# The first feed-forward split over the token halves: 256 tokens between the slots of the last two expert tiles, 256 after them

## The diff under test

While tiles 2 and 3 are gathered, tokens 0 to 255 (tiles 0 and 1, finished by slot 12 of tile 2) get their whole first feed-forward. Its 1584 matmuls of 256 columns are cut into 68 units: 44 blocks of the first product, and three units (8, 8 and 6 of the 22 pieces) for each of the 8 blocks of the second. A unit goes behind an expert slot every 3.2 slots, from slot 30 of tile 2 (`UNIT_TICK`). Each unit has a load by SP (up to 512 KB), a rounding by ScalarE three slots ahead, a subtraction by VectorE two slots ahead; VectorE takes the block's result two slots later. The loops of TensorE and ScalarE over these two tiles are written out by slot; the steps that bring tile t-1 back move to slots 1 to 12; the 16 routing pieces for tile 3 go three at a time behind each 8th slot of tile 2, since their buffers are used by the feed-forward's. The stage `ffn1` then runs for tokens 256 to 511 alone: the same 1584 matmuls at 256 columns, the same loads, with four weight slots in place of two in its first product.

```diff
-def gemm(nc, tag, w, kt, operands, nblocks, evacuation, norm=None, early=None, following=None):
+def gemm(nc, tag, w, kt, operands, nblocks, evacuation, norm=None, early=None, following=None, width=T, slots=SLOT):
...
-                sp.dma_start(raw[:, 1], source(1)).then_inc(w_in[1], 16)
+                for n in range(1, slots):
+                    sp.dma_start(raw[:, n], source(n)).then_inc(w_in[n], 16)
...
-                nc.vector.tensor_tensor(w_lo[:, n % SLOT], raw[:, n % SLOT], w_hi[:, n % SLOT].bitcast(F32),
+                nc.vector.tensor_tensor(w_lo[:, n % slots], raw[:, n % slots], w_hi[:, n % slots].bitcast(F32),
                                         ALU.subtract).then_inc(parted, 1)
...
+HALF = T // 2
+TICK_TURN, TICK_ADD, TICK_SQUARE, TICK_SUM, TICK_ROOT, TICK_SCALE = 1, 4, 5, 8, 10, 12
+TICK_EXPS = (15, 39)
+TICK_X_SQUARE, TICK_X_LOW, TICK_X_SUM, TICK_X_ROOT, TICK_X_INVERT = 14, 17, 18, 20, 22
+UNITS1 = [(0, n, 0, KD) for n in range(2 * KF)] + [(1, n, k, min(KD, KF - k)) for n in range(KD) for k in range(0, KF, KD)]
+UNIT_TICK = [30 + 16 * j // 5 + (2 if j >= 2 * KF else 0) for j in range(len(UNITS1))]
+UNIT_AT = {tick: (j,) for j, tick in enumerate(UNIT_TICK)}
+HIGH_AT = {tick - 3: (j,) for j, tick in enumerate(UNIT_TICK)}
+LOW_AT = {tick - 2: (j,) for j, tick in enumerate(UNIT_TICK)}
+LAST_UNIT = [j for j, (table, _, first, count) in enumerate(UNITS1) if first + count == (KF if table else KD)]
+TAKE_AT = {UNIT_TICK[j] + 2: (n,) for n, j in enumerate(LAST_UNIT)}
+SILU_AT = {UNIT_TICK[2 * m] + 2: (m,) for m in range(KF)}
...
+        f_rstd = rstd[:, 0:HALF]
...
+            sp.wait_ge(f_summed, 1)
+            for j, (_, _, _, count) in enumerate(UNITS1):
+                if j >= SLOT:
+                    sp.wait_ge(f_parted, j - SLOT + 1)
+                sp.dma_start(f_raw[:, j % SLOT, 0:count], unit_source(j)).then_inc(f_in[j % SLOT], 16)
...
+            def sum_slot(t, at):
+                b = at % GROUPS
+                pe.wait_ge(diagonals, t * SLOTS + at + 1)
+                pe.wait_ge(uv_in[b], (t * ROUNDS + at // GROUPS + 1) * 16)
+                for half in range(2):
+                    mm = nc.tensor.matmul(total[:, t % 2, half], diag[:, b], v[b][:, half * T:(half + 1) * T], start=False, stop=False)
+                mm.then_inc(used, 1)
...
+            def ffn_unit(j):
+                table, block, first, count = UNITS1[j]
+                n = block + table * 2 * KF
+                if j == 0:
+                    pe.wait_ge(copied, TT - 1)
+                pe.wait_ge(f_parted, j + 1)
+                if first == 0 and n >= 2:
+                    pe.wait_ge(f_free, n - 1)
+                blocks = KF if table else KD
+                for k in range(first, first + count):
+                    if table:
+                        if n == 2 * KF:
+                            pe.wait_ge(f_own, 3 * k + 3)
+                        x_high, x_low = a_hi[k], a_lo[k]
+                    else:
+                        if j == 0:
+                            pe.wait_ge(f_x_parted, k + 1)
+                        x_high, x_low = f_x_hi[:, k], f_x_lo[:, k]
+                    high, low = f_hi[:, j % SLOT, k - first], f_lo[:, j % SLOT, k - first]
+                    nc.tensor.matmul(ffn_bank(n), high, x_high, start=(k == 0), stop=False)
+                    nc.tensor.matmul(ffn_bank(n), high, x_low, start=False, stop=False)
+                    mm = nc.tensor.matmul(ffn_bank(n), low, x_high, start=False, stop=(k == blocks - 1))
+                mm.then_inc(f_used, 1)
...
-                else:
+                elif t == 1:
...
+                else:
+                    for at in range(SLOTS):
+                        sum_slot(t, at)
+                        if at == TICK_TURN:
+                            if t + 1 < TT:
+                                pe.wait_ge(copied, t + 1)
+                            else:
+                                pe.wait_ge(f_rooted, 1)
+                            turn_back(t - 1)
+                        if at == TICK_SUM:
+                            sum_back(t - 1)
+                        if t == 2 and at == TICK_X_SUM:
+                            sum_ffn_squares()
+                        if unit := UNIT_AT.get((t - 2) * SLOTS + at):
+                            ffn_unit(*unit)
...
+            def gelu_slot(t, at):
+                b, g = at % GROUPS, t * SLOTS + at
+                col = slice(b, b + 1)
+                act.wait_ge(dots, g + 1)
+                nc.scalar.activation(act_[:, col], dot[:, col], ACT.Gelu).then_inc(gelus, 1)
+                act.wait_ge(gelus, g + 1)
+                nc.scalar.activation(scale_[:, col], act_[:, col], ACT.Copy, scale=gate[:, t, at:at + 1]).then_inc(weights, 1)
+                act.wait_ge(weights, g + 1)
+                nc.scalar.activation(diag[:, b], consts("ident"), ACT.Copy, scale=scale_[:, col]).then_inc(diagonals, 1)
...
+            def square_ffn():
+                act.wait_ge(back_scaled, 2)
+                nc.scalar.activation(f_sq, x[:, :, 0:HALF], ACT.Square).then_inc(f_squared, 1)
...
+            def high_x_ffn(k):
+                nc.scalar.activation(f_x_hi[:, k], x[:, k, 0:HALF], ACT.Copy, scale=ffn_weight[:, k:k + 1]).then_inc(f_x_rounded, 1)
...
+            def high_unit(j):
+                count = UNITS1[j][3]
+                act.wait_ge(f_in[j % SLOT], 16 * (j // SLOT + 1))
+                if j >= SLOT:
+                    act.wait_ge(f_used, j - SLOT + 1)
+                nc.scalar.copy(f_hi[:, j % SLOT, 0:count], f_raw[:, j % SLOT, 0:count]).then_inc(f_rounded, 1)
+
+            def silu_ffn(m):
+                act.wait_ge(f_free, 2 * m + 1)
+                nc.scalar.activation(f_silu[:, m % 2], f_silu[:, m % 2], ACT.Silu).then_inc(f_silu_made, 1)
...
+                if t >= 2:
+                    for at in range(SLOTS):
+                        gelu_slot(t, at)
+                        if t == 2:
+                            if at in TICK_EXPS:
+                                half = TICK_EXPS.index(at)
+                                exponentials(2 * t + 5 + half, HEAD_HALVES[half])
+                            if at == TICK_X_SQUARE:
+                                square_ffn()
+                                for k in range(KD):
+                                    high_x_ffn(k)
+                            if at == TICK_X_ROOT:
+                                root_ffn()
+                        if at == TICK_SQUARE:
+                            square_back(t - 1)
+                        if at == TICK_ROOT:
+                            root_back(t - 1)
+                        if unit := HIGH_AT.get((t - 2) * SLOTS + at):
+                            high_unit(*unit)
+                        if pair := SILU_AT.get((t - 2) * SLOTS + at):
+                            silu_ffn(*pair)
+                    store(t)
+                    continue
...
+            def dot_slot(t, at):
+                b = at % GROUPS
+                dve.wait_ge(uv_in[b], (t * ROUNDS + at // GROUPS + 1) * 16)
+                a.tensor_tensor_reduce(out=u[b], in0=u[b], in1=h_tok[:, t], scale=1.0, scalar=0.0,
+                                       op0=ALU.mult, op1=ALU.add, accum_out=dot[:, b:b + 1]).then_inc(dots, 1)
...
+            def low_x_ffn(k):
+                dve.wait_ge(f_x_rounded, k + 1)
+                a.scalar_tensor_tensor(out=f_x_lo[:, k], in0=x[:, k, 0:HALF], scalar=ffn_weight[:, k:k + 1], in1=f_x_hi[:, k].bitcast(F32),
+                                       op0=ALU.mult, op1=ALU.subtract).then_inc(f_x_parted, 1)
+
+            def invert_ffn():
+                dve.wait_ge(f_rooted, 1)
+                a.reciprocal(f_rstd, f_rstd).then_inc(f_inverted, 1)
+                dve.wait_ge(f_inverted, 1)
+
+            def low_unit(j):
+                count = UNITS1[j][3]
+                dve.wait_ge(f_rounded, j + 1)
+                some = slice(0, count)
+                a.tensor_tensor(f_lo[:, j % SLOT, some], f_raw[:, j % SLOT, some], f_hi[:, j % SLOT, some].bitcast(F32),
+                                ALU.subtract).then_inc(f_parted, 1)
+
+            def take_ffn(n):
+                dve.wait_ge(f_used, LAST_UNIT[n] + 1)
+                if n >= 2 * KF:
+                    k = n - 2 * KF
+                    a.scalar_tensor_tensor(out=x[:, k, 0:HALF], in0=ffn_bank(n), scalar=0.5, in1=x[:, k, 0:HALF],
+                                           op0=ALU.mult, op1=ALU.add).then_inc(f_free, 1)
+                elif n % 2 == 0:
+                    a.tensor_tensor(f_silu[:, n // 2 % 2], ffn_bank(n), f_rstd, ALU.mult).then_inc(f_free, 1)
+                else:
+                    m = n // 2
+                    product = f_product[:, m % 2]
+                    dve.wait_ge(f_silu_made, m + 1)
+                    a.tensor_tensor(product, ffn_bank(n), f_silu[:, m % 2], ALU.mult).then_inc(f_free, 1)
+                    dve.wait_ge(f_free, n + 1)
```

(29 more changed lines are left out.)

140 lines of the change are left out of this document (85 added, 55 removed).

## What the kernel has to compute

```python
def peer_ffn(h, wq, keys, u_tab, v_tab):
    ...
        # 8 heads x 16 = 128 experts of 16384 are chosen for each token
        ug = jnp.take(u_tab, idx, axis=0)
        act = jax.nn.gelu(jnp.einsum('td,thkd->thk', xb, ug).astype(jnp.float32), approximate=False)
        vg = jnp.take(v_tab, idx, axis=0)
        return jnp.einsum('thk,thkd->td', (gate * act).astype(xb.dtype), vg)

first block:   x = x + peer_ffn(rmsnorm(x), ...);  x = rmsnorm(x, norm_f_w)
second block:  x = x + 0.5 * _swiglu(_rmsnorm(x, n1_g), ffn1_w_in, ffn1_w_out)
               h = _rmsnorm(x, n2_g);  h @ w_in ...   (the mixer, then the second feed-forward)

def _swiglu(x, w_in, w_out):                # w_in: 1024 x 5632, w_out: 2816 x 1024
    gate, up = jnp.split(x @ w_in, 2, axis=-1)
    return (jax.nn.silu(gate) * up) @ w_out
```

## Baseline

| | us |
|---|---|
| median of three executions | 3078.02 |
| span of the profiled execution, the only time that is given for it | 3084.2 |
| the four expert tiles, 538 to 1835 | 1297 |
| first feed-forward, 1846 to 2231 | 385 |
| TensorE busy in the span | 2712.5 (88%) |
| VectorE, ScalarE, POOL busy | 1812.4, 1107.5, 769.1 |

### Its profile

The page is one execution under the profiler, slowest core; times in us unless marked ns, Lnnn a source line. Parts: engine busy times, 40 slices in busy tenths (PEclk is TensorE's granted clock), DMA queues, the critical chain, the costliest instruction groups (busy, mean ns, idle before and its releaser), DMA issues. The chain is left out here.

```text
span 3084.2 us, 41267 instructions
## 1 busy us (share of the span) xinstructions
PE 2712.5 (88%) x14406; PEld 1729.5 (56%) x14406; DVE 1812.4 (59%) x3526; ACT 1107.5 (36%) x2573; POOL 769.1 (25%) x658
## 2 busy tenths in 40 slices
PE   8979999877787787877877879999999999899998
PEld 6668878322233333333322227887766676678876
DVE  7966568666766666666644556443266744554432
ACT  5622232434433443343433333222135355322221
POOL 0311011544545454454555530000000000100000
PEclk9989999989999899899999999999999999899999
DMA  4120123999999999999999972333131112233231
GB/s 151 68 81 4 45 89 130 419 402 411 404 406 421 409 417 397 420 415 416 414 421 420 421 295 100 95 95 116 51 110 56 59 58 65 78 100 95 88 126 46
DMA packets 117168, 679.58 MB, mean 220 GB/s; under 512 B 12969, under 2 KB 16297, under 8 KB 49449
## 3 DMA queue, kind: packets, MB, share of 16 engines
q0 software_dynamic: 73728, 536.90, 42.3%
q1 hardware_dynamic: 42152, 138.76, 13.8%
q10 hardware_dynamic: 1152, 2.10, 0.2%
HBM read 672.47 MB, written 7.86 MB: 221 GB/s over the span
## 5 line engine op out<-in xcount | busy, mean ns | idle before, releaser
L2074 PE MATMUL expert_total<-uv_rows,h 128*128 128x512 f32 x1536 | 724.2, 607 | 108.6 <-ACT h L2169 108.3
L2360 DVE CUSTOM_DVE_ANT_0 uv_rows<-uv_rows,h_tok 128x1024 f32<-128x1024 f32 x384 | 469.2, 1225 | 424.5 <-DMA uv_rows<-in_peer_uv,expert_ids 424.2
L2074 PEld LDWEIGHTS expert_total<-uv_rows,h 128*128 128x128 f32 x1536 | 273.4, 189 | 553.5 <-ACT h L2169 301.4
L2015 POOL DMA_INDIRECT uv_rows<-in_peer_uv,expert_ids x384 | 477.6, 1244 | 339.3 <-PE expert_total L2074 256.3
L2164 ACT ACTIVATE expert_acts<-expert_dots 128x1 f32<-128x1 f32 x512 | 103.7, 203 | 672.2 <-DVE expert_dots L2360 667.7
L298 PE MATMUL ffn_in_out<-ffn_h_hi,ffn_in_w_hi 128*128 128x512 f32 x702 | 282.2, 402 | 11.9 <-DVE ffn_in_w_lo L385 11.9
L2074 PE MATMUL expert_total<-uv_spare,h 128*128 128x512 f32 x256 | 168.9, 795 | 140.1 <-ACT h L2169 140.1
L299 PE MATMUL ffn_in_out<-ffn_h_lo,ffn_in_w_hi 128*128 128x512 f32 x702 | 280.4, 399 | 0.0
L300 PE MATMUL ffn_in_out<-ffn_h_hi,ffn_in_w_lo 128*128 128x512 f32 x702 | 280.3, 399 | 0.0
L377 DVE TENSOR_TENSOR ffn_in_w_lo<-ffn_in_w,ffn_in_w_hi 128x1024 fp32r<-128x1024 f32 x86 | 105.3, 1225 | 215.7 <-ACT ffn_in_w_hi L328 215.6
L2169 ACT ACTIVATE h<-const_sb,expert_weights 128x128 f32<-128x128 f32 x512 | 205.5, 401 | 16.7
(11 more groups left out here) (502 smaller groups left out, 4696.7 us busy)
## 6 DMA issues: line engine op xcount, KB each, us to landing
ffn_in_w<-in_ffn_w_in SPq DMA_DIRECT2D x86, 512.0 KB, 3.5
...
```

Source lines behind the costliest of these rows:

```text
L2015: nc.gpsimd.indirect_dma_start(out=uv[first + j].rearrange("p a d -> p (a d)"), out_offset=None, in_=uv_tab, in_offset=bass.IndirectOffset ...
L2074: mm = nc.tensor.matmul(total[:, t % 2, half], diag[:, b], v[b][:, half * T:(half + 1) * T], start=False, stop=False)
L2360: a.tensor_tensor_reduce(out=u[b], in0=u[b], in1=h_tok[:, t], scale=1.0, scalar=0.0, op0=ALU.mult, op1=ALU.add, accum_out=dot[:, b:b + 1]) ...
```

## Expected

The full DMA queue was taken to bound tiles 2 and 3, TensorE `ffn1`. `ffn1` gains 166 us, the tiles cost 105: 61 off the median of 3078 gives 3017 us, range 2982 to 3072.

## On the chip

The changed kernel takes **3023.18 us** (median of four executions, 3022.49 to 3023.36) against 3077.02 of the kernel before on the same chip, 54 us less. Forecast were 3017 and a gain of 61.

What follows compares the result with a forecast made beforehand.

Steps and rivals of the forecast that it cites:

- A matmul at 256 columns takes 0.120 to 0.127 us: In `ffn1`, half the columns bring a matmul from 0.226 to 0.233 us down to 0.120 to 0.127.
- Rival A: Weight loads set TensorE's pace, 0.188 us per 256-column matmul: 3121 us, slower; chance 0.08.
- The chain of 6.1 us a pair takes over: First product of `ffn1`: VectorE and ScalarE taking turns set 20 pairs of blocks at 6.1 us, 122 us.
- The start ahead of them: First product of `ffn1`, ahead of its 40 steady blocks: 11.5 us of matmuls and 10.5 of waits.
- A stall of 5 to 6 us before the second product's second block: Second product of `ffn1`: TensorE waits 5 to 6 us for the second block's low part, since block one ends sooner.
- The transfers at 2.8 us per MB: Tiles 2 and 3: 68 added weight loads, 34.6 MB, cost 97 us of the full DMA queue.
- The first 48 slots take 138 us, and bursts 6 more: Start of tile 2: VectorE's work of 133 us sets 138 with waits; 10 us routing bursts add 6.
- `take_ffn` costs nothing, as VectorE needn't wait: Tiles 2 and 3: VectorE takes a unit's result two slots later, without waiting while TensorE keeps up.
- TensorE fits at 90%: Tiles 2 and 3: TensorE needs 8.5 us per 3.2 slots and a unit, where DMA takes 9.4.
- Rival B: Tiles 2 and 3: the row ring runs dry and gathers stop during units, DMA share under 0.92: 3117 to 3217; chance 0.12.
- C: Tiles 2 and 3: waits between VectorE, TensorE and ScalarE cost 0.6 to 1 us a unit, 3058 to 3085; chance 0.06.
- +105: Tiles 2 and 3: total added cost in us, 99 for transfers and VectorE's stretch plus 6 for bursts.

Runs made afterwards that it cites:

- silu_behind: Changed kernel with ScalarE's silu of an even block moved behind the odd block's high part: 3024.44 us, ratio 0.983.
- two_slots: Changed kernel with two weight slots instead of four in the first product of `ffn1`: 3030.25 us, ratio 0.9852.
- no_loads_one_matmul: Changed kernel without 66 of the 68 unit weight loads and with one matmul per unit: 2959.14 us.
- one_matmul: Changed kernel with one matmul per unit instead of 24 or 18, loads, splitting and takes kept: 3020.46 us.
- routing_spread: Changed kernel with tile 3's routing pieces one at a time behind slots 2, 4 and 7 of each eight: 3015.31 us, ratio 0.9784.
- no_routing: Changed kernel without tile 3's routing, its experts and gates copied from tile 2: 3002.44 us.
- units_late: Changed kernel with one routing piece behind every 4th slot of tile 2 and units from slot 50, every third slot: 3010.42 us, ratio 0.9781.
- no_unit_loads: Changed kernel without 66 of the units' 68 weight loads, so units multiply stale weights: 2994.39 us.

## Looking back

### Why the prediction was right, point by point

The sign, the size and the places came out: stores 755.7 apart for 749, first product 147 us for 144, second 77 for 75. The border at 2098 lies 1.8 us behind the first product's last matmul, the one at 2104 before lay 0.1 us behind it; drawn alike the two are 145 and 79. One step of the forecast failed all the same, and others missed each in its own way. By its steps:

1. *A matmul at 256 columns takes 0.120 to 0.127 us.* It takes 0.118 in the first product (2.84 us for 24) and 0.119 to 0.120 in the second, the lower end. The Trainium skill's 0.109 (TensorE: Matmul & The Clock Gate, Back-to-back issue gap) is not reached: the trace does not agree. Rival A (0.15 or more) falls.
2. *The chain of 6.1 us a pair takes over.* It does, at 12.69 / 2 = 6.35 us a pair, but only for the last ten pairs; the ten before run at TensorE's 5.68. silu_behind showed the chain by moving one instruction, two_slots why it starts late. The 40 blocks took 120 us for 122: the term came out by two errors that cancel, a pair too cheap and too many pairs. The start ahead of them took 25 us for 22.
3. *A stall of 5 to 6 us before the second product's second block.* There it is, with 3.96. But the first block ended 15 us after the first product's last matmul, where I had 10.
4. *Not in the sum:* what TensorE does behind such waits. Behind 4.47 us of waiting 18 matmuls take 0.21 us in place of 0.12, 1.7 us more; behind the 3.96 us another 16; and the same happens behind the wait for the squares' sum. Steps 3 and 4 are what the second product took above the forecast.
5. *The transfers at 2.8 us per MB.* Too dear: 2.49 by the queues, and tile 3 had 16.9 MB, not 18.9. Tile 3 took 365.9 us for 372. That they cost at all, and cannot hide, no_loads_one_matmul beside one_matmul showed: 37 us in tile 3 for 17 MB, 2.2 us per MB of elapsed time. By the queues' 2.49 the tiles' cost would have been some 10 us less than I had.
6. *The first 48 slots take 138 us, and bursts 6 more.* **This is the step that failed**: they took 157. VectorE's work was right (133 predicted, 132 measured), but I gave its waits 5 us and they are 23. VectorE was to be over 90% busy, and is at 84%. I had costed each step of bringing tile 1 back, each low part and each take by its own duration, as if its input were ready. routing_spread shows that bunching is about half of it: with the same work the waits are 14 us. The rest is there without bursts: 3.2 us of it, the wait to add tile 1's result, come before the first burst, and one_matmul, without the takes' waits, gives 6.6 us. That the waits grow because all steps come due at once behind a burst of 10 us without a dot is my reading, not a measurement. no_routing shows what is to be had (26 us); units_late takes 31 out of this stretch, of which some 15 come back as bytes behind.
7. *`take_ffn` costs nothing, as VectorE needn't wait.* It does wait for TensorE: 24 us in 13 waits in tile 3. There the waits cost next to nothing, since one_matmul takes them away and gives 2.1 us. In the first 48 slots they are 5.4 us (3.4 and 2.0), and count.
8. *TensorE fits at 90%.* 341.78 of 366 is 93%; one_matmul shows that it hides, no_unit_loads that only 27 us are left. Rival B (the ring runs dry, share under 0.92) came in the first 157 us alone, at 0.91, and there more by the routing than by the units: without the routing the share is 1.00, with the units' matmuls left out 6.6 us come back. C's waits came (point 7), its cost did not.

Against the forecast, the first 48 slots took 13 us more, and what follows took 5 us (228.0 for 233) and 6 us less. Counted by stores there are 4.7 us more: tile 3's first dot starts 5.1 us ahead of tile 2's store, tile 2's first dot only 0.4 us ahead of tile 1's. Together that is some 6 us, which is why +111 stands so close to +105: errors of both signs, and the closeness is partly luck.
